# Encoder layer on one core: second direction's gates behind all merge-gate chunks, value chunks as products of parts

## The diff under test

The gates of the second direction go behind chunks gb 2 and gb 3. Value chunks are split and multiplied as parts like the others; value chunk 0 moves behind the yb chunks, and value chunk 2 ahead of q. VectorE takes the high parts of chunks gb 2, gb 3, yb 0, yb 1 and yb 2. Gate ga 3 and the layer norm's root are read earlier on ScalarE, the lambda steps come behind the first norm, and some first expert loads come later and into other tiles.

```diff
 PRODUCTS
-    + [("ln_mean", 0), ("ga", 3), ("gb", 0), ("ln_var", 0), ("gb", 1)]
-    + [(n, i) for i in range(4) for n in ("ra1", "ri1")] + [("gb", 2), ("gb", 3)]
-    + [("yb", i) for i in range(4)] + [("ya", i) for i in range(4)]
-    + [("wo", i) for i in range(4)] + [("v", 0), ("sum_x1", 0), ("v", 1)]
+    + [("ln_mean", 0), ("ga", 3), ("gb", 0), ("ln_var", 0), ("gb", 1), ("gb", 2), ("gb", 3)]
+    + [(n, i) for i in range(4) for n in ("ra1", "ri1")]
+    + [("yb", i) for i in range(4)] + [("v", 0)] + [("ya", i) for i in range(4)]
+    + [("wo", i) for i in range(4)] + [("v", 1), ("sum_x1", 0), ("v", 2)]
     + [("q", i) for i in range(4)]
-    + [("score", h) for h in range(HEADS)] + [("v", 2), ("v", 3)]
+    + [("score", h) for h in range(HEADS)] + [("v", 3)]
...
+        v_hi = split_tile("v_hi", [P, KT, T], place["ring"] + 8 * CHUNK * 4)
+        v_lo = split_tile("v_lo", [P, KT, T], place["ring"] + 9 * CHUNK * 4)
...
 SyncE: first expert chunks
-                if CHUNKS[n] == ("wo", 2):
-                    load_first(4)
                 if CHUNKS[n] == ("wo", 3):
                     sp.wait_ge(yb_read, 4)
-                    load_first(5)
+                    load_first(4)
...
                 if CHUNKS[n] == ("q", 1):
                     sp.wait_ge(mg_done, 4)
-                    load_first(6)
+                    load_first(5)
             wait_product(sp, "v", 3)
+            load_first(6)
             load_first(7)
...
 ScalarE
-            a.wait_ge(lam_abs, 1)
-            a.activation(lam[:, 2], lam_ps[:, 0], ACT.Exp).then_inc(lam_exp, 1)
             for half in range(2):
                 a.activation(lru_a[:, ks, :], xT[:, ks, :], ACT.Square).then_inc(x_sq, 1)
+            a.wait_ge(lam_abs, 1)
+            a.activation(lam[:, 2], lam_ps[:, 0], ACT.Exp).then_inc(lam_exp, 1)
...
             split_w("cv", 0)
+            split_w("xr", 0)
             root(2, stat("sum_m2"))
-            split_w("xr", 0)
...
             lru_sigmoids(0, (2, 3))
+            merge_gate("ga", 3)
...
             lru_powers(0)
+            root(3, stat("ln_var"))
             lru_roots(0)
-            root(3, stat("ln_var"))
-            merge_gate("ga", 3)
-            split_after("ga", 3)
             merge_gate("gb", 0)
-            split_after("gb", 0)
             merge_gate("gb", 1)
             ... # swish
+            merge_gate("gb", 2)
+            merge_gate("gb", 3)
             lru_sigmoids(1, range(4))
             lru_tanhs(1)
             lru_exponentials(1)
             lru_powers(1)
             lru_roots(1)
-            merge_gate("gb", 2)
-            merge_gate("gb", 3)
             split_after("yb", 0)
+            split_after("yb", 1)
             for i in range(4):
                 a.wait_ge(lru_ready, i + 1)
                 a.activation(lru_hi[:, 2 * i:2 * i + 2, :], scan_in[i], ACT.Copy).then_inc(lr_hi, 1)
-            split_after("yb", 1)
             split_after("yb", 2)
             split_after("yb", 3)
+            copy_v(0)
+            split_after("v", 0)
...
+                if i == 1:                      # in the loop of the squares of x1
+                    split_after("wo", 1)
             a.activation(fin[:, 2:3], ones[:, 0:1], ACT.Sqrt)
-            copy_v(0)
+            split_after("wo", 2)
+            split_after("wo", 3)
+            copy_v(1)
             root(4, stat("sum_x1"))
             split_x(lru_u, h_ready, h2_hi, start=KT)
             a.activation(fin[:, 2:3], ones[:, 0:1], ACT.Exp)
-            split_after("wo", 2)
-            copy_v(1)
-            split_after("wo", 3)
+            split_after("v", 1)
+            copy_v(2)
+            split_after("v", 2)
...
 TensorE: project() goes; project_parts() takes token_major
+                        w, w_rest = w_hi[:, b, k, :], w_lo[:, n % PRE_SLOTS, k, :]
+                        if token_major:
+                            terms = ((hi[:, k, cols], w), (hi[:, k, cols], w_rest), (lo[:, k, cols], w))
...
+            def project_v(i):
+                project_parts("v", i, (v_hi, v_lo), arrives=(lambda k: (v_lo_ready, 1)) if i == 0 else None,
+                              token_major=True)
...
 VectorE
+            split_after("ga", 3)
             sum_tiles(ln_squares, ln_sq, 1)
+            split_after("gb", 0)
+            variance("ln_var")
             lru_squares(0)
-            variance("ln_var")
-            lru_scan(0, (0, 1))
             inverse_root(3, "ln_var")
             ... # cv normed, ln_ready
-            lru_scan(0, (2, 3))
             split_after("gb", 1)
-            lru_inputs(1)
-            wait_product(v, "ri1", 3)
+            lru_scan(0, range(4))
+            split_after("gb", 2)
             ... # high and low parts of swish
-            split_after("gb", 2)
+            split_after("gb", 3)
+            lru_inputs(1)
+            wait_product(v, "ri1", 3)
+            nc.vector.tensor_copy(v_hi[:, :, :], memT).then_inc(v_hi_ready, 1)
+            lo_part(v_lo, memT, v_hi, slice(0, KT), (v_hi_ready, 1), v_lo_ready)
             lru_squares(1)
-            split_after("gb", 3)
             lru_scan(1, range(4))
...
             sum_tiles(lru_a[:, :, :], x1_sq, 4)
-            split_after("wo", 1)
```

More of the change, by code:

```diff
@@ L78 @@
 CHUNK_AT = {name: i for i, name in enumerate(CHUNKS)}
-SPLIT = [x for x in CHUNKS if x[0] != "v"]
-SPLIT_AT = {name: i for i, name in enumerate(SPLIT)}
 def encoder_kernel(nc, xT_d, memT_d, par_d, w_in, lru_w_a, lru_w_i, w_rnn_out, w_conf_out, w_out,
@@ L198, in encoder_kernel @@
         more_slots = [x[:, :, :].rearrange("p k t -> p (k t)")[:, 0:CHUNK] for x in (glu, xr, gl, hT)]
-        expert_slot = ([ring[:, 10, :], ring[:, 11, :], more_slots[2], ring[:, 7, :], ring[:, 8, :], more_slots[1],
-                        more_slots[0], ring[:, 9, :]] + [ring[:, i, :] for i in (3, 4, 0, 5, 1, 6, 2)]
+        expert_slot = ([ring[:, 10, :], ring[:, 11, :], more_slots[2], ring[:, 7, :], more_slots[1], more_slots[0],
+                        ring[:, 8, :], ring[:, 9, :]] + [ring[:, i, :] for i in (3, 4, 1, 5, 2, 6, 0)]
                        + [more_slots[3]])
@@ L223, in encoder_kernel @@
         mem_hi, mem_done = sem("mem_hi"), sem("mem_lo_ready")
+        v_hi_ready, v_lo_ready = sem("v_hi_ready"), sem("v_lo_ready")
         lr_hi, lr_done, mg_hi, mg_done, at_hi, at_done = map(sem, (
@@ L299, in split_w_hi @@
         def split_w_hi(eng, copy, name, i):
-            s, n = SPLIT_AT[(name, i)], CHUNK_AT[(name, i)]
-            b = s % SPLIT_BUFS
+            n = CHUNK_AT[(name, i)]
+            b = n % SPLIT_BUFS
             eng.wait_ge(pre_loaded[n % PRE_SLOTS], 16 * (n // PRE_SLOTS + 1))
-            if s >= SPLIT_BUFS:
-                wait_product(eng, *SPLIT[s - SPLIT_BUFS])
+            if n >= SPLIT_BUFS:
+                wait_product(eng, *CHUNKS[n - SPLIT_BUFS])
             for ks in (slice(0, HALF), slice(HALF, KT)):
@@ L440, in _ @@
             pool.memset(xr[:, :, LRU_LEFT + T:], 0.0).then_inc(consts, 1)
-            for s, chunk in enumerate(SPLIT):
-                if s == 2:
+            for n in range(len(CHUNKS)):
+                if n == 2:
                     pool.memset(lru_gate_w, 0.0).then_inc(zeroed, 1)
-                b, n = s % SPLIT_BUFS, CHUNK_AT[chunk]
+                b = n % SPLIT_BUFS
                 for half, ks in enumerate((slice(0, HALF), slice(HALF, KT))):
-                    pool.wait_ge(w_hi_ready[b], 2 * (s // SPLIT_BUFS) + half + 1)
+                    pool.wait_ge(w_hi_ready[b], 2 * (n // SPLIT_BUFS) + half + 1)
                     pool.tensor_tensor(w_lo[:, n % PRE_SLOTS, ks, :], pre_slot[n % PRE_SLOTS][:, ks, :],
@@ L469, in split_after @@
             def split_after(name, i):
-                split_w(*SPLIT[SPLIT_AT[(name, i)] + SPLIT_BUFS])
+                split_w(*CHUNKS[CHUNK_AT[(name, i)] + SPLIT_BUFS])
             def split_x(src, ready, done, start=0):
@@ L633, in _ @@
                 a.activation(qT[:, 2 * i:2 * i + 2, :], pair(ps("q", i)), ACT.Copy).then_inc(q_ready, 1)
-                if i == 0:
-                    split_after("q", 0)
+                if i < 3:
+                    split_after("q", i)
             for h in range(HEADS):
@@ L641, in _ @@
                                  accum_out=sm[:, 2, h, t:t + 1]).then_inc(sexp_ready, 1)
-            split_after("q", 1)
-            copy_v(2)
-            split_after("q", 2)
+            split_after("q", 3)
             copy_v(3)
@@ L652, in _ @@
                     a.activation(x_hi[:, 2 * i:2 * i + 2, :], pair(ps(name, i)), ACT.Copy).then_inc(at_hi, 1)
-            split_after("q", 3)
+            split_after("v", 3)
             split_after("o", 0)
@@ L728, in sum_partitions, with project_parts @@
                                  stop=True).then_inc(product, 1)
-            def project(name, i, src, token_major=False, arrives=None):
+            def project_parts(name, i, parts, arrives=None, token_major=False):
+                dst = product_bank(name, i)
```

(33 more changed lines are left out.)

## The computation

```python
# x: 256 tokens x 1024, mem: 256 x 1024, all f32
h = rms_norm(x, g);  z = h @ w_in          # xr | gr | cv | cg | ga | gb, 1024 columns each
xc  = conv4(xr)                            # depthwise
y_a = (rg_lru_bidirectional(xc) * gelu(gr)) @ w_rnn_out      # "ya"
      # per direction d: r, i = sigmoid(xc @ w_a[d]), sigmoid(xc @ w_i[d])   "ra<d>", "ri<d>"
      # a = exp(log_a * r); u = sqrt(1 - a*a) * i * xc; h_t = a_t h_(t-1) + u_t   (scan over tokens)
y_b = silu(layer_norm(conv31(cv * sigmoid(cg)))) @ w_conf_out                # "yb"
x  += (sigmoid(ga) * y_a + sigmoid(gb) * y_b) @ w_out                        # "wo"
h = rms_norm(x, g2); m = rms_norm(mem, g3)
q, k, v = h @ w_q, m @ w_kv[:, :1024], m @ w_kv[:, 1024:]    # 4 heads
x  += softmax(q k^T / 16) v @ w_o                                            # "o"
x  += top4_of_32_experts(rms_norm(x, g4));  out = rms_norm(x, g5)
```

## The kernel as it stood

| | |
|---|---|
| median of 3 runs | 1344.2 us (1342.28 to 1344.67) |
| profiled execution | 1343.29 us; its span 1341.2 us; mean granted TensorE clock 0.988 |
| TensorE matmul busy | 1244.1 us (93%) |
| VectorE, ScalarE, GpSimd busy | 419.5, 334.5, 236.9 us |
| DMA | 463.42 MB, 346 GB/s on average; 416 to 418 GB/s from 400 to 1000 us |
| first matmul of the first expert job | 397.11 us |

### One profiled run, no edit

How to read it: one execution, slowest core, us unless ns; L and a number is a source line. 1 busy time by engine, 2 the same in 40 slices (tenths; PEclk the granted TensorE clock), 3 DMA queues, 4 the chain that set the end, 5 groups by cost and what they waited for, 6 DMA issues and landing times.

```text
span 1341.2 us, 17307 instructions
## 1 busy us (share of the span) xinstructions
PE 1244.1 (93%) x6706; PEld 635.7 (47%) x6706; DVE 419.5 (31%) x912; ACT 334.5 (25%) x498; POOL 236.9 (18%) x112
## 2 busy tenths in 40 slices
PE   6999969999989999999999989999999989999996
PEld 6999959999963333333322222322322222223222
DVE  5999978342231211121111111211111112111112
ACT  5545597434321111111111111111111111111111
POOL 4898655935500000000000000000000000000000
PEclk9999989999989999999999999999999999999999
DMA  6665424974459999999999999999999999999996
GB/s 226 162 220 189 157 95 151 342 243 144 155 209 418 418 417 417 417 418 418 418 418 418 418 417 417 417 418 418 418 418 418 418 417 417 417 418 418 418 418 250
DMA packets 132486, 463.42 MB, mean 346 GB/s; under 512 B 12450, under 2 KB 65826, under 8 KB 99554
## 3 DMA queue, kind: packets, MB, share of 16 engines
q1 hardware_dynamic: 132018, 461.66, 87.0%
q10 hardware_dynamic: 432, 1.26, 0.3%
HBM read 461.84 MB, written 1.05 MB: 345 GB/s over the span
## 4 chain that ended last, share of the span: by engine, by line
PE 39%; DMA 23%; SPq 17%; DVE 15%; ACT 4%; issue 2%; POOL 0%; ACTq 0%; DVEq 0%
DMA ring<-in_exp_w_up 22%; SPq L333 17%; PE bank L972 14%; PE bank L993 8%; DVE y_ps L1105 7%; PE bank L764 3%; PE bank L768 3%; PE bank L766 3%; PE bank L745 2%; PE y_ps L939 1%; DVE val L1373 1%; DVE val L1376 1%; DVE val L1370 1%; PE bank L984 1%; PE bank L721 1%
## 5 line engine op out<-in xcount | busy, mean ns | idle before, releaser
L972 PE MATMUL bank<-ring,lru_a 128*64 128x512 f32 x1536 | 356.5, 600 | 44.3 <-DMA ring<-in_exp_w_up 37.1
L449 POOL TENSOR_TENSOR w_lo<-ring,w_hi 128x1024 fp32r<-128x1024 f32 x96 | 231.2, 2437 | 127.7 <-ACT w_hi L467 94.8
L972 PEld LDWEIGHTS bank<-ring,lru_a 128*64 128x64 f32 x1536 | 100.8, 137 | 280.5 <-issue 157.7
L1370 DVE TENSOR_SCALAR val<-bank 128x512 f32<-128x512 f32 x32 | 22.1, 692 | 506.4 <-PE bank L972 506.4
L993 PE MATMUL bank<-ring,lru_a 128*64 128x512 f32 x768 | 174.6, 596 | 0.0
L764 PE MATMUL bank<-x_hi,w_hi 128*128 128x256 f32 x576 | 163.0, 283 | 5.0 <-POOL w_lo L449 3.4
L766 PE MATMUL bank<-x_hi,w_lo 128*128 128x256 f32 x576 | 161.6, 281 | 0.0
L690 ACT ACTIVATE val<-val 128x512 f32<-128x512 f32 x32 | 20.2, 630 | 501.6 <-DVE val L1370 501.6
L764 PEld LDWEIGHTS bank<-x_hi,w_hi 128*128 128x128 f32 x576 | 109.3, 190 | 6.6 <-issue 6.4
L766 PEld LDWEIGHTS bank<-x_hi,w_lo 128*128 128x128 f32 x576 | 108.8, 189 | 0.2
L768 PE MATMUL bank<-h_lo,w_hi 128*128 128x256 f32 x384 | 108.3, 282 | 0.0
(11 more groups left out here) (260 smaller groups left out, 1368.0 us busy)
## 6 DMA issues: line engine op xcount, KB each, us to landing
ring<-in_exp_w_up SPq DMA_DIRECT2D x192, 1024.0 KB, 20.6
ring<-in_exp_w_down SPq DMA_DIRECT2D x96, 1024.0 KB, 25.5
ring<-in_w_in SPq DMA_DIRECT2D x24, 1024.0 KB, 5.2
gl<-in_exp_w_up SPq DMA_DIRECT2D x16, 1024.0 KB, 19.0
xr<-in_exp_w_up SPq DMA_DIRECT2D x16, 1024.0 KB, 18.4
glu<-in_exp_w_up SPq DMA_DIRECT2D x16, 1024.0 KB, 19.6
hT<-in_exp_w_up SPq DMA_DIRECT2D x16, 1024.0 KB, 20.9
ring<-in_xa_w_kv SPq DMA_DIRECT2D x8, 1024.0 KB, 5.5
```

The source lines that it names most:

```text
L449: pool.tensor_tensor(w_lo[:, n % PRE_SLOTS, ks, :], pre_slot[n % PRE_SLOTS][:, ks, :], w_hi[:, b, ks, :], ALU.subtract).then_inc(w_lo_read ...
L972: last = nc.tensor.matmul(dst[CAP * half:CAP * (half + 1), :], xg[:, k % 4, CAP * (k // 4):CAP * (k // 4 + 1)], w[:, col + 512 * half:col ...
```

## Expected

TensorE was taken to set the pace before the experts, the weight stream from the first expert job on. Gains of 18.5 us minus about 9 gave near 10, called 11: 1333 us, range 1326 to 1339.

## Timing with the edit

New time over old: 0.9981, so close to no change.

The changed kernel takes 1341.8 us (median of 20 runs, 1339.69 to 1343.27) against 1344.55 us before: 0.9981 of the time, 95% interval 0.9975 to 0.9988. It gains 2.8 us where 11 were forecast. One of the 20 executions of the kernel before took 2303.2 us; the median isn't moved by it.

A forecast was written before the change was run, and what follows sets the result against it.

The forecast's parts named there:

- the wait for ya 0's weights: First ya chunk: ScalarE cuts its high part only behind the scan output's casts; about 4 us of new waiting given back.
- The idle time in front of the second direction's gates goes, 10 us, and the clock doesn't dip there: Second direction's gates: gb 2 and 3 fill waits of 5.5 and 4.6 us, about 10 us; steady clock may give 2.
- the 2 us for the clock: Second direction's gates: a TensorE clock that doesn't dip there may give 2 us.
- The squares ahead of lambda's exponential bring 1.5 us: Start: of TensorE's 9.1 us idle, 1.5 us expected, as the squares no longer queue behind lambda's exponential.
- Plain value chunks take 6.9 us and chunks of parts 5.6, which saves 5.2 us: Value chunks: 6.9 us each when plain, 5.6 us as parts; four of them save 5.2 us.
- Small waits: Given back: some 1.5 us kept at the second direction's gates, about 1 us at the last yb chunk.
- Between wo and q the shorter value chunks gain nothing: Between wo and q: the norm and q 1's high part are the path; 2.6 us lost from the sum.
- Behind the scores one value chunk is left of 13.8 us and the softmax fits under it: Behind the scores: one value chunk is left of 13.8 us, and the softmax was expected to fit under it.
- The end moves by as much as the first expert job: Experts: the weight stream sets the pace, so the end moves with the first job's start, if loads stay off the path.
- The sum: Whole kernel: 18.5 us gained minus about 9 given back, near 10; called 11 with half the given-back terms uncertain.

## Afterwards

### Why the prediction was wrong

The prediction was 1333 us, 1326 to 1339; the kernel takes 1341.8. The direction was right, the size was not.

The main cause is a wait for a PSUM bank that the forecast left out. Each product waits until the product four places earlier has been read out of its bank, and value chunk 0 takes the bank of yb chunk 0. VectorE multiplies yb 0 out of it only behind the whole second scan and the building of its output, at 234.9 us, though the product was there near 207.5. TensorE, 15.2 us ahead when it began yb 0, stood 7.1 us in front of value chunk 0, then did it at a lowered clock in 7.1 us instead of 5.8. With the read of yb 0 moved ahead of the building of the scan's output the kernel took 1338.4 us and that wait was gone; with the weights of ya 0 split earlier too, 1336.6; with yb 1 read early as well, 1332.8, and ya 0 began at 233.46 us instead of 242.76. Of the three steps (3.4, 1.8 and 3.7 us) the second isn't clear of the scatter. That the last kernel takes the time that was forecast is in part luck: it also lacks the wait for ya 0's weights, for which the forecast had given back 4 us, while other terms were too hopeful.

Point by point:

- *The idle time in front of the second direction's gates goes, 10 us, and the clock doesn't dip there.* Right in its place: both waits are gone, the granted clock from 150 to 200 us is 1.00 instead of 0.90, and yb 0 begins 15.2 us earlier (2.7 us of that are there at 150 us). But with the gates put back where they were the kernel took 1345.2 us, so only 3.4 us of it reach the end; and the 2 us for the clock didn't come, as it fell to 0.82 between 217 and 245 us instead, where it had been 1.00.
- *The squares ahead of lambda's exponential bring 1.5 us.* TensorE's first wait fell from 9.1 to 7.0 us and it ran 2.7 us ahead at the first direction's gates.
- *Plain value chunks take 6.9 us and chunks of parts 5.6, which saves 5.2 us.* A value chunk of parts is that short only to within 0.3 us (with value chunk 0 put back behind wo, two of them behind the scores took 11.7 us, where two plain ones took 13.8), and little of the saving reached the end: with the gates put back and all the rest of the change in place, the kernel was no faster than before (1345.2 against 1344.3 us in the same round).
- *Then about 4 us of new waiting, set by the high part of ya 0's weights, which ScalarE makes behind the casts of the scan's output, some 4 us earlier than before.* This is the step that failed: it left out the bank. ya 0 started 3.0 us later than before (242.76 against 239.80 us), and the wait, 7.1 us, was for a bank ahead of value chunk 0. ScalarE's cast of these weights, too, came only 2.0 us earlier (234.16 against 236.15). I had followed the weights and the data of each chunk but not the rule that a product waits until the product four places earlier has been read. A fifth product behind yb 0 was there before as well, ya 0 itself, but TensorE then came to it at 239.8 us, after the read, which began at 236.9; with 15.2 us of lead it had to come before it. That VectorE's reads of yb wait for the scan's output and write into its buffers is in the code before. With value chunk 0 put back behind wo the kernel took 1341.9 us: moving it was worth nothing, since the same bank then held up ya 0 for 8.6 us.
- *Small waits: 1.5 us stay at the gates, about 1 us at the last yb chunk.* At the gates 0.6 us stayed, but 1.2 us of a new wait came at a sum of the layer norm and 1.3 us in front of yb 0. The last yb chunk waited 2.1 us for GpSimd's low part of its weights and then took 7.4 us at a lowered clock, where it took 5.9 in the variants whose clock stayed up: about 3.6 us where 1 was counted.
- *Between wo and q the shorter value chunks gain nothing.* Right; it even cost 0.8 us: from the end of wo to q 1 it took 22.0 us (287.87 to 309.85) against 21.2 (284.75 to 305.90), with a wait of 3.4 us for GpSimd's low part of q 1.
- *Behind the scores one value chunk is left of 13.8 us and the softmax fits under it.* Right: 5.9 us instead of 13.8, and no wait in front of the transposes. These 7.9 us turned the deficit of 5.1 us at the scores into a lead of 3.0.
- *The end moves by as much as the first expert job.* Right to about 1 us: the job came 3.2 us earlier, the profiled execution ended 2.0 us earlier, and the median fell by 2.8. In the version at 1332.8 us the job came 10.8 us earlier and the profiled execution ended 10.2 earlier.
- *The sum.* The terms give some 9.5 us, and it was rounded up to 11 with no row for the rest.

A plain f32 value chunk took 6.91 us and one of three f32r products of parts 5.6 to 5.8 us at full clock. The Trainium skill, page "FP8 and Floating Point Precision", section "TensorE Precision Notes", counts four passes for a true FP32 product. This trace comes near it: 6.91 us against 5.62, the mean of the four wo chunks, is 1.23 to 1, where four passes against three would be 1.33.

What stays open: how much of the loss of the gates' 10 us would also have been there with plain value chunks and the old high parts on ScalarE; that split of the change wasn't tried alone. Nor was the early read of yb 1 without the earlier split of ya 0's weights, or the early reads in the kernel before; there TensorE had no wait for these banks. What makes the clock fall behind the same wait of 2.1 us in one kernel and not in another is not shown either.

### What to carry to other kernels

When products are reordered over a ring of banks, write down for each product which earlier one's bank it takes and where, in its engine's program, the reader of that one stands. A read placed behind a long dependent chain is harmless as long as the products in between last longer than the chain, and becomes the limit when the engine arrives earlier. If a reader is late only because its destination is a buffer that is still in use, give it another (here the gate's own tile). After the reordering that and one weight cast moved ahead brought 9.0 us, where the reordering by itself had brought 2.8.

### What was not expected of the hardware

Casts of VectorE stretch while GpSimd subtracts. In the changed kernel, by the timelines of GpSimd and VectorE, the first two casts of swish's high part took 4.80 us together, from 196.58 us on, while the next ones took 0.28 us each; GpSimd had begun two subtractions at 196.14:

```profile
196.14 5.08 POOL L449 TENSOR_TENSOR w_lo<-ring,w_hi 128x1024 fp32r<-128x1024 f32 x2 [3.59 <-DVE w_hi L308]
```

```profile
196.58 4.80 DVE L1175 CAST swish_hi<-cv 128x256 fp32r<-128x256 f32 x2
201.29 0.41 DVE L1029 TENSOR_TENSOR swish_lo<-cv,swish_hi 128x256 fp32r<-128x256 f32 x1
201.63 0.28 DVE L1175 CAST swish_hi<-cv 128x256 fp32r<-128x256 f32 x1
```

Each of the two casts lasts as long as one subtraction (2.4 to 2.5 us). It is part of why yb 0 waited 1.3 us for the low part of its activations. Multiplications of two tiles in SBUF stretch as well: with the weights of ya 0 split earlier, GpSimd subtracted until 235.1 us, and two multiplications of VectorE took 1.58 and 1.54 us where they had taken 0.69, so that it came to the read of yb 1 at 237.64 us instead of 235.75. The Trainium skill, page "SBUF — State Buffer", section "Who interferes with whom", says of the port pair that the two engines share: "Whoever issues first gets the shared pair for the whole instruction; the other **fully blocks** (not throttle)", and counts casts among the operations that can take it. This trace agrees, with 2.4 us for a cast of 0.28. The size of this cost on the end wasn't measured by a run of its own.
